# Adding each expert tile's weighed rows to their tokens by accumulating DMAs, and the last tile's rows on their own

**Profile.** How to read it: one execution, slowest core, us unless ns; L and a number is a source line. 1 busy time by engine, 2 the same in 40 slices (tenths; PEclk the granted TensorE clock), 3 DMA queues, 4 the chain that set the end, 5 groups by cost and what they waited for, 6 DMA issues and landing times.

```text
span 789.3 us, 10839 instructions
## 1 busy us (share of the span) xinstructions
PE 764.9 (97%) x3739; PEld 622.0 (79%) x3739; DVE 493.4 (63%) x702; ACT 450.4 (57%) x590; POOL 208.8 (26%) x124
## 2 busy tenths in 40 slices
PE   7999999999999999999999999999999999999994
PEld 4788777777787888888888788887778888888782
DVE  5704476576644302322022668999999999999888
ACT  5244656565553323323221546887888887888862
POOL 3644433232233444344442522000000000000033
PEclk9999999999999999999999999999999999999998
DMA  8569999782122253323327537999999999999965
GB/s 299 183 215 386 365 333 388 276 329 81 54 81 81 81 193 100 108 81 105 102 86 264 194 114 275 404 409 408 409 410 409 409 410 409 409 409 356 395 253 205
DMA packets 134318, 206.74 MB, mean 262 GB/s; under 512 B 10813, under 2 KB 65669, under 8 KB 134278
## 3 DMA queue, kind: packets, MB, share of 16 engines
q1 hardware_dynamic: 126084, 188.80, 65.7%
q10 hardware_dynamic: 5890, 9.04, 3.1%
q0 software_dynamic: 2304, 8.39, 2.9%
HBM read 157.95 MB, written 48.25 MB: 261 GB/s over the span
## 4 chain that ended last, share of the span: by engine, by line
PE 82%; DVE 7%; ACT 2%; ACTq 2%; issue 2%; DMA 2%; POOL 2%; DVEq 0%; SPq 0%; POOLq 0%
PE ps L1052 24%; PE ps L1054 24%; PE ps L1053 24%; DVE w_lo L389 3%; PE ps L1342 2%; PE ps L1146 1%; PE ps L1174 1%; PE ps L1157 1%; PE ps L1295 1%; POOL raw_mg L656 1%; PE ps L1269 1%; DMA x<-in_x 1%; PE ps L1349 1%; ACTq L877 1%; DVE xT_lo L1959 1%
## 5 line engine op out<-in xcount | busy, mean ns | idle before, releaser
L383 POOL TENSOR_TENSOR w_lo<-raw,w_hi 128x1024 fp32r<-128x1024 f32 x72 | 173.6, 2414 | 253.1 <-ACT w_hi L371 253.1
L371 ACT ACTIVATE w_hi<-raw 128x1024 fp32r<-128x1024 f32 x73 | 76.9, 1058 | 191.9 <-PE ps L1054 164.4
L1052 PE MATMUL ps<-xn_hi,w_hi 128*128 128x512 f32 x352 | 140.6, 399 | 0.0
L1054 PE MATMUL ps<-xn_hi,w_lo 128*128 128x512 f32 x352 | 137.2, 390 | 0.0
L1053 PE MATMUL ps<-xn_lo,w_hi 128*128 128x512 f32 x352 | 137.1, 389 | 0.0
L1052 PE MATMUL ps<-w_hi,xT_hi 128*128 128x512 f32 (+1 forms) x248 | 97.0, 391 | 2.2 <-DVE w_lo L389 2.2
L1054 PE MATMUL ps<-w_hi,xT_lo 128*128 128x512 f32 (+1 forms) x248 | 95.2, 384 | 0.0
L1053 PE MATMUL ps<-w_lo,xT_hi 128*128 128x512 f32 (+1 forms) x248 | 94.9, 383 | 0.0
L656 POOL DMA_INDIRECT raw_mg<-slots,slot_idx x7 | 7.8, 1117 | 280.4 <-DMA slots<-y_tile 278.6
L1052 PEld LDWEIGHTS ps<-xn_hi,w_hi 128*128 128x128 f32 x352 | 66.1, 188 | 16.2 <-issue 2.0
L1053 PEld LDWEIGHTS ps<-xn_lo,w_hi 128*128 128x128 f32 x352 | 66.1, 188 | 14.0 <-issue 1.0
(11 more groups left out here) (311 smaller groups left out, 1476.3 us busy)
## 6 DMA issues: line engine op xcount, KB each, us to landing
slots<-raw SPq DMA_DIRECT2D x65, 512.0 KB, 7.2
raw<-in_w_in SPq DMA_DIRECT2D x52, 512.0 KB, 4.1
raw_mg<-in_exp_w_down SPq DMA_DIRECT2D x35, 512.0 KB, 11.0
raw<-in_exp_w_gate SPq DMA_DIRECT2D x29, 512.0 KB, 11.6
raw_a<-in_exp_w_gate SPq DMA_DIRECT2D x26, 512.0 KB, 11.0
raw_c<-in_exp_w_up SPq DMA_DIRECT2D x24, 512.0 KB, 11.9
raw_mg<-in_exp_w_up SPq DMA_DIRECT2D x22, 512.0 KB, 11.1
raw<-in_exp_w_up SPq DMA_DIRECT2D x15, 512.0 KB, 11.7
```

Of the source, the lines that this page charges most:

```text
L371: nc.scalar.activation(w_hi[:, b % HI_SLOTS, :], raw_buf(b), ACT.Copy)\
L383: eng.tensor_tensor(w_lo[:, b % HI_SLOTS, :], raw_buf(b), w_hi[:, b % HI_SLOTS, :].bitcast(F32), ALU.subtract)\
L1052: pe.matmul(dst, hi_l, hi_r, start=start, stop=False)
L1054: return pe.matmul(dst, lo_l, hi_r, start=False, stop=stop)
```

**Starting point.**

- median of 3 runs: 791.16 us (790.5 to 791.67)
- profiled execution: 791.86 us, its span 789.3 us
- PE / DVE / ACT / POOL busy: 97% / 63% / 57% / 26% of the span
- DMA, slices 27 to 36 of 40: busy 9 tenths or more, about 409 GB/s
- a load into raw_c, issue to landing (median of 24): 11.9 us
- a store of `slots` rows from xn on ACT's queue, 560 to 760 us (median of 10): 6.0 us

**Computes.**

```python
def hierarchical_moe(x, ...):             # 512 tokens of 1024, 16 experts, 2 per token
    ...                                   # combine[t, e]: weight of expert e for token t, 0 for 14 of 16
    for e in range(N_EXPERTS):
        h = jax.nn.silu(xt @ w_gate[e]) * (xt @ w_up[e])      # 1024 -> 512
        y = y + combine[:, e:e + 1] * (h @ w_down[e])         # 512 -> 1024
    return y

x = x + hybrid_mixer(rms_norm(x, norm1_g), ...)               # called x2 below
x = x + hierarchical_moe(rms_norm(x, norm2_g), ...)
return rms_norm(x, final_norm_g)
```

**Modification.** x2 is also stored into a DRAM tensor `acc`. DRAM `info` gets for every slot its token and its weight: GpSimd scatters them in eight DMAs of 128 x 8 bytes once the weights are known, and loads the table back. ACT scales each tile's result by its rows' weights as it takes it out of PSUM, and GpSimd adds the 128 rows to `acc` at their tokens by an indirect DMA with `compute_op=add`, each after the one before has landed. Unused slots point at 128 spare rows of `acc`. At the end the four groups of `acc` are loaded, normed and scattered to `out`, without the tokens that have a row in the last tile; these tokens' rows are gathered, get the last tile's result from PSUM, and are normed and scattered by themselves. The one-hot matmuls are gone. The sums for the weights come before tile 1 instead of between tiles 4 and 6, and the table of overflow tiles after tile 1.

```diff
...
 PER_EXPERT = TOK // P
-SLOT_TILES = NE * PER_EXPERT + 1
-ZERO_ROW = (SLOT_TILES - 1) * P
+SLOT_TILES = NE * PER_EXPERT
 PLACED = (2, 3, 3)
@@ -114,6 +113,8 @@
 def build(nc, a, out):
     slots = nc.dram_tensor("slots", [SLOT_TILES * P, D], F32, kind="Internal").ap()
+    acc = nc.dram_tensor("acc", [TOK + P, D], F32, kind="Internal").ap()
+    info = nc.dram_tensor("info", [P * SLOT_TILES, 2], I32, kind="Internal").ap()
     toep = nc.dram_tensor("toep", [HEADS, 3 * P], F32, kind="Internal").ap()
     w_in = a["w_in"][0]
...
@@ -490,10 +483,20 @@
                 if r == 7:
                     sp.wait_ge(S["mg_done"], KD)
                 load_block(EVEN, r, tile_source(0, 0, r))
+            def store_x2(half, t0, t1):
+                at = slice(512 * half, 512 * (half + 1))
+                sp.wait_ge(S["x2_done"], NT * half + t1)
+                sp.dma_start(acc[t0 * P:t1 * P, at].rearrange("(t p) n -> p t n", p=P), x_rows[:, t0:t1, at])\
+                  .then_inc(S["acc_in"], 16)
             for r in range(8):
                 if 1 <= r <= RAW_MIX:
                     lo_wait(sp, B_EXP - RAW_MIX + r - 1)
                 if r == RAW_MIX + 1:
+                    store_x2(0, 0, NT)
+                    for t in range(NT - 1):
+                        store_x2(1, t, t + 1)
                     sp.wait_ge(S["w_used"], B_EXP)
                 load_block(ODD, r, tile_source(1, 0, r))
@@ -528,6 +531,7 @@
                 load_block(ODD, r, tile_source(1, 0, r))
                 sp.sem_inc(even_in[r], 16)
             load_rows(2 * PER_EXPERT, x_even, S["x_even_in"], 1)
+            store_x2(1, NT - 1, NT)
             for r in range(PER_TILE):
                 if r == 8:
...
-                at = slice(512 * c, 512 * (c + 1))
-                sp.wait_ge(S["y_norm"], NT + c)
-                sp.dma_start(out[0, (NT - 1) * P:NT * P, at], y_lo(NT - 1)[:, at]).then_inc(S["y_out"], 16)
-            sp.wait_ge(S["y_out"], 16 * (NT + 1))
+            sp.wait_ge(S["y_added"], n_stop * 16 + 16 * (PAIRED - 1))
+            for t in range(NT):
+                sp.dma_start(x_rows[:, t, :], acc[t * P:(t + 1) * P, :]).then_inc(rows_in[t], 16)
+            sp.wait_ge(S["y_out"], 16 * NT)
+            sp.wait_ge(S["z_out"], 16)
...
+            pool.iota(slot_info[:, :, 0], pattern=[[0, SLOT_TILES]], base=TOK, channel_multiplier=1)\
+                .then_inc(S["consts_pool"], 1)
+            pool.memset(slot_info[:, :, 1], 0).then_inc(S["consts_pool"], 1)
+            for t in range(NT):
+                pool.iota(pick_info[:, t, :, 0], pattern=[[0, 2]], base=t * P, channel_multiplier=1)\
+                    .then_inc(S["consts_pool"], 1)
+            pool.wait_ge(S["consts_pool"], 17)
+            pool.dma_start(info.rearrange("(p b) n -> p (b n)", p=P), info_words).then_inc(S["info_filled"], 16)
             for b in range(B_OUT + AHEAD + 1, B_EXP):
...
@@ -652,26 +662,85 @@
                 x2_power(t)
                 scatter(t - 1)
             scatter(NT - 1)
-            def gather(k, dst, t):
-                pool.indirect_dma_start(
-                    dst, None, slots,
-                    bass.IndirectOffsetOnAxis(ap=slot_idx[:, 2 * t + k:2 * t + k + 1], axis=0))\
-                    .then_inc(got_in[k][t], 16)
-            pool.wait_ge(S["routed"], NT + 1)
-            pool.wait_ge(S["y_even_stored"], 16 * (PAIRED // 2 + 1))
-            pool.wait_ge(S["y_odd_stored"], 16 * (PAIRED // 2))
-            pool.wait_ge(S["before_last_stored"], 16)
+            chained = [0]
+            def link(ins):
+                chained[0] += 1
+                ins.then_inc(S["pool_chain"], 1)
+                pool.wait_ge(S["pool_chain"], chained[0])
+            pool.wait_ge(S["info_filled"], 16)
+            pool.wait_ge(S["weighed"], 2)
             for t in range(NT):
-                gather(0, y_lo(t), t)
-                gather(1, y_hi(t), t)
-            for t in range(NT):
+                for k in range(2):
+                    pool.indirect_dma_start(
+                        info, bass.IndirectOffsetOnAxis(ap=info_idx[:, 0, 2 * t + k:2 * t + k + 1], axis=0),
+                        pick_info[:, t, k, :], None).then_inc(S["info_out"], 16)
+            pool.wait_ge(S["info_out"], 16 * 2 * NT)
+            pool.dma_start(info_words, info.rearrange("(p b) n -> p (b n)", p=P)).then_inc(S["info_in"], 16)
+            pool.wait_ge(S["info_in"], 16)
+            def add_result(j, block, rows=y_home):
+                if j is not first:
+                    pool.wait_ge(S["y_added"], j * 16)
+                pool.tensor_copy(tokens[:, :], info_words[:, bass.ds(block * 2, 1)]).then_inc(S["tokens_in"], 1)
+                pool.wait_ge(S["acc_in"], 16 * (NT + 1))
+                pool.wait_ge(S["tokens_in"], j + 1)
+                pool.wait_ge(S["y_act"], j + 1)
+                pool.indirect_dma_start(acc, bass.IndirectOffsetOnAxis(ap=tokens[:, 0:1], axis=0), rows, None,
+                                        compute_op=ALU.add).then_inc(S["y_added"], 16)
+            def block_of(i):
+                return pool.value_load(block_table[0:1, bass.ds(i + 1, 1)], min_val=0, max_val=SLOT_TILES - 1)
+            first = 0
+            add_result(first, 0)
+            add_result(1, PER_EXPERT)
+            pool.wait_ge(S["tab"], 1)
+            n_stop = pool.value_load(tile_table[0:1, 0:1], min_val=NE - PAIRED, max_val=MAX_TILES - PAIRED)
+            with pool.Fori(2, n_stop + (PAIRED - 2)) as j:
+                add_result(j, block_of(j))
+            last_block = block_of(n_stop + (PAIRED - 1))
+            add_result(n_stop + (PAIRED - 2), block_of(n_stop + (PAIRED - 2)), y_tile[:, :])
+            pool.wait_ge(S["y_added"], n_stop * 16 + 16 * (PAIRED - 1))
+            link(pool.tensor_copy(last_info[:, :], info_words[:, bass.ds(last_block * 2, 2)]))
+            pool.indirect_dma_start(z_home, None, acc, bass.IndirectOffsetOnAxis(ap=last_info[:, 0:1], axis=0))\
+                .then_inc(S["z_in"], 16)
+            def y_power(t):
                 pool.wait_ge(S["y_stat"], t + 1)
                 pool.tensor_tensor(stat[:, 7, t:t + 1], stat[:, 6, t:t + 1], minus_half[:, :], ALU.pow)\
                     .then_inc(S["y_rstd"], 1)
+            def rows_out(t):
+                if t == 0:
+                    pool.wait_ge(S["y_norm_act"], 1)
+                else:
+                    pool.wait_ge(S["y_norm_dve"], t)
+                pool.indirect_dma_start(out[0], bass.IndirectOffsetOnAxis(ap=out_rows[:, t:t + 1], axis=0),
+                                        x_rows[:, t, :] if t else y_weighed, None,
+                                        bounds_check=TOK - 1, oob_is_err=False).then_inc(S["y_out"], 16)
+            pool.wait_ge(S["out_rows_in"], 1)
+            pool.wait_ge(rows_in[0], 32)
+            pool.tensor_tensor(y_weighed, x_rows[:, 0, :], gf_rows[:, :], ALU.mult).then_inc(S["y_weighed"], 1)
+            y_power(0)
+            y_power(1)
+            rows_out(0)
+            y_power(2)
+            rows_out(1)
+            y_power(3)
+            rows_out(2)
+            pool.wait_ge(S["y_stat"], NT + 1)
+            pool.tensor_tensor(stat[:, 4, 3:4], stat[:, 4, 2:3], minus_half[:, :], ALU.pow).then_inc(S["y_rstd"], 1)
+            rows_out(3)
+            pool.wait_ge(S["z_norm"], 2)
+            pool.indirect_dma_start(out[0], bass.IndirectOffsetOnAxis(ap=last_info[:, 0:1], axis=0), z_weighed, None,
+                                    bounds_check=TOK - 1, oob_is_err=False).then_inc(S["z_out"], 16)
         @block.scalar
...
@@ -937,15 +1006,12 @@
                 n = at.i
                 act.wait_ge(S["w_used"], used)
-                act.wait_ge(at.y_free, at.y_count)
-                act.activation(at.y, ps[:, 5:7, :].rearrange("p a n -> p (a n)"), ACT.Copy).then_inc(S["y_act"], 1)
-                act.wait_ge(S["y_act"], n + 1)
-                act.dma_start(slots[bass.ds(block * P, P), :], at.y).then_inc(at.y_free, 16)
-            for name in ("y_even_stored", "y_odd_stored", "y_last_stored"):
-                act.sem_inc(S[name], 16)
-            act.sem_inc(S["y_act"], 1)
+                act.wait_ge(S["info_in"], 16)
+                act.wait_ge(S["tokens_in"], n)
+                act.activation(y_home, ps[:, 5:7, :].rearrange("p a n -> p (a n)"), ACT.Copy,
+                               scale=info_words[:, bass.ds(block * 2 + 1, 1)].bitcast(F32)).then_inc(S["y_act"], 1)
...
-                    act.wait_ge(S["sel_ps"], 1)
-                    act.activation(sel.rearrange("p k n -> p (k n)"), ps[:, 4, :], ACT.Copy).then_inc(S["sel_done"], 1)
                 if s == 6:
                     before_block = block_of(n_stop + (PAIRED - 2))
                     act.wait_ge(S["w_used"], loop_block(at.i, 6))
-                    act.wait_ge(S["y_last_stored"], at.y_count)
-                    act.activation(y_tile[:, :], ps[:, 5:7, :].rearrange("p a n -> p (a n)"), ACT.Copy)\
```

(264 more changed lines are left out.)

9 lines of the change are left out of this document (removed).

**After the run.** Change in run time: +1.2%.

The changed kernel takes 801.73 us (median of 4 runs, 801.45 to 802.09) against 791.05 us beside it: ratio 1.0125, 95% interval 1.0109 to 1.0141, so 10.7 us slower. The span of the profiled execution is 799.4 us, that of before was 789.3 us.

A forecast was written before the change was run, and what follows sets the result against it. PE looked like the expert stage's limit, with the DMA engines as full. 791.2 + 9 (late weights) + 1 (start) - 3 (end) gave about 798, then 797 us with some made good in the last two tiles; range 786 to 807.

The forecast's parts named there:

- a second read of 1.28 us: Expert stage, result's accumulating DMA: reading acc takes DMA time like its own transfer, 1.28 us a tile, 15 to 17 us overall.
- The lead of the loads: Expert stage, weight buffers: a reloaded buffer lands near 540.9 and is read at 547.75, so 6.9 us to spare.
- PE falls 8 to 10 us behind: Expert stage: second reads cost 15 to 17 us, less 6.9 us to spare, leaving PE waiting for weights.
- The small scatters and early sums: Ahead of the first result: small scatters and earlier weight sums on DVE may add 0 to 2 us.
- The step that failed: After PE's last matmul: gathers, placing matmuls and sums go, so output ends 2 to 4 us earlier relative to it.
- the last add's landing: At the end: the last add must land before acc is read back; only the earlier store was cited, no separate size.
- the part to be made good: Last two tiles: they load less densely, making good some of the shortfall, about 798 to 797 us.
- The other case that the forecast named: Expert stage and end: accumulate costs little over the store, no late weights, shorter end counts, about 788 us; faster 0.32.

**Why the forecast of slower was right and its end was not.**

**The main cause: adding into DRAM takes the DMA engines twice as long as storing, in a stage where they had nothing to spare.** The kernel before filled them, share 1.05 at 410 GB/s, while PE was busy all the time. The forecast had no row for an accumulating DMA and supposed a second read of 1.28 us. Measured from 600 to 640 us, one add took 2.62 us of the 16 engines' time where a store of the same 512 KB took 1.28 us. With all 15 adds turned into plain scatters of the same rows, and nothing else changed, the kernel took 0.9949 of the time of before instead of 1.0125, and PE no longer waited for weights.

The Trainium skill, "Collectives: The Full Stack", section "Part 3: Why 7× under link rate — side-by-side accounting", explains why a reduce-scatter runs at half the rate of an all-gather: its add needs two source reads, and both go through the same read ring. The 2.62 us against 1.28 us agree with that; no run here tells a second read from another way of taking twice the time.

**The lead of the loads, the time from a weight block's landing to its use, was forecast as 6.9 us; the size was about right, the loads held out a little longer.** Each add costs 1.34 us more than a store, so about five adds use up 6.9 us. With the weight sums left out, where PE did not stall at the start, ACT first waited for a weight at 598 us, after the fifth add. In the changed kernel it did so at 633 us, after the seventh, and the first slow tile was the ninth; PE's stall at the start may have given its loads the difference, which no run shows by itself. From then on the DMA engines set the pace: with the add counted as two, a tile is 15 transfers of 1.28 us, 19.2 us, and 19.23 us were measured, against PE's own 17.7 us.

**The forecast that PE falls 8 to 10 us behind, waiting for weights, was right.** The last expert matmul began at 779.50 us instead of 769.82 us, 9.7 us later; with all transfers plain it began at 769.67 us.

**The small scatters and early sums, put at 0 to 2 us ahead of the first result, cost 4.3 us there and almost nothing in the sum.** The 4.3 us were 2.0 us of PE waiting, the granted clock at 0.91 of full speed from 490 to 510 us, and 0.7 us of ACT waiting for GpSimd, which had waited for the token table. By the eighth result 0.5 us was left, as the tiles after the first ran at 17.7 us. Those of before took 18.2 us on average up to there, with DVE's small sums and tables between their weight blocks.

**The step that failed is the end, forecast to come 2 to 4 us earlier relative to PE's last matmul.** Before, 19.5 us lay between the start of the last expert matmul and the end of the span (769.82 to 789.3; the placing matmuls lay in it); after, 19.9 us (779.50 to 799.4). The forecast had judged the end without the adds: with all transfers plain it was 15.9 us (769.67 to 785.6), 3.6 us shorter. It had named the last add's landing, but set only the store of before beside it, which landed in 2.60 us. The add took 8.13 us, and the late weights were being loaded beside it. That it waits for the add before it cost only about 0.3 us: it was issued 1.04 us after ACT had the result out of PSUM, and 0.79 us after with all transfers plain. With that last one alone made plain, it still took 6.66 us, against 3.46 us with all of them plain. So the adds cost about 9.8 us ahead of PE's end and 4.0 us behind it, 13.8 us between the spans of 799.4 and 785.6 us, and the rest of the change gives back 3.7 us (789.3 to 785.6).

**The sum.** The forecast was 791.2 us, plus 9 for late weights, plus 1 for the start, less 3 at the end, about 798, and 797 with some made good in the last two tiles. Between the spans 9.7 us were lost before PE's last expert matmul and 0.4 us after it, 10.1 us; between the medians 10.7 us, 801.7 us in all. The range held, but the time is 4.7 us above the 797. Of that 3.4 us are the end term, and 1.2 us the part to be made good, of which nothing was seen: the lag was 9.4 us at the fourteenth result and 9.7 us at PE's end.

The other case that the forecast named, an add no dearer than the store and 788 us, is what the kernel with plain transfers shows, at 787.0 us on the same scale: the condition was wrong, its price about right.

The late start as the cause was tried too. With the weight sums left out the clock stayed at full speed and the first result came 1.2 us earlier. With plain transfers PE's end came 1.5 us earlier for it. With the adds the gain was gone by the eighth result (159.9 us after the last scatter into `slots`, against 160.0 us). The times of these kernels, on the same scale, were 785.1 us against 787.0 us and 799.3 us against 801.7 us, too near each other for their intervals; a share of some 2 us for the start is not excluded, one of 10 us is.

**What to carry to other kernels.**

Count what a change asks of the DMA engines in busy time of the engines, not in bytes: here the bytes per tile stayed the same and the busy time rose by 1.34 us. Where a stage has DMA share 1.0 and a busy PE side by side, measure the lead of a buffer, from landing to use, and divide it by the extra time per tile: that tells roughly after how many tiles the loads come late. And the last transfer of such a stage lands late as well, so an end that waits for it has to be priced with the queues as the change leaves them.

**What the runs showed of the hardware that was not expected.**

- A 512 KB add of 128 rows into DRAM counted 144 packets and 0.52 MB, like a plain store, but took 2.62 us of the 16 engines instead of 1.28 us. Packets and MB do not show the difference, and the GB/s fell from 409 to 382 with the engines full; the share by queue shows it. A plain indirect scatter of the same rows took 1.28 us too.
- Twelve small DVE instructions, 2.6 us together, made PE wait 2.0 us, until 495.12 us. The granted clock was then 0.50, the lower of its two levels (1.2 of 2.4 GHz), from 496 to 498 us and 1.00 again in 499 to 500 us, which makes 0.91 over the 20 us window. With two copies in place of the twelve, the clock was 1.00 in the same window.
- Eight indirect DMAs of 128 x 8 bytes and the load of the table took from 493.56 us to 515.48 us, 22 us for 8 KB of scattered bytes, while the DMA engines were full.
